# Conditioning sums reduced on VectorE, fewer waits in the band products, own split fused with its shift, in a two-layer retention and pooling trunk

## The chip, the cores and the metric

The program runs on all 8 cores of one Trainium2 chip. Each core computes the output of 128 of the 1024 latent tokens and the cores do not exchange data. The metric is the device time of the slowest core, in microseconds (us).

## The reference, cut to what matters

Two layers over a latent stream `x` (1024 tokens, 1024 channels). Layer 0 mixes tokens by bidirectional retention with 256 context tokens as a prefix, layer 1 by centred average pooling with windows 2, 4, 8 and 16. Each mixer is followed by a SwiGLU channel mixer of 2816 hidden units. Before each of the four sub-layers stands an RMSNorm, and the conditioning vector `c` gives its shift, scale and gate:

```python
sh1, sc1, g1, sh2, sc2, g2 = split(silu(c) @ ada_w[i] + ada_b[i], 6)
h = rmsnorm(x, norm1_w[i]) * (1 + sc1) + sh1
x = x + g1 * mixer(h)
x = x + g2 * swiglu(rmsnorm(x, norm2_w[i]) * (1 + sc2) + sh2, ffn_w_in[i], ffn_w_out[i])
```

`silu(c) @ ada_w` is one row times a matrix of 1024 x 6144 for each of the two layers. That row of 12288 numbers is called the conditioning here. Its first 2048 columns are needed at once, the other 10240 later.

## The kernel before

The work is a fixed sequence of stages, each with its own program for each engine and a barrier at its end. In order: **keys** (`phase_keys`: the first conditioning columns, queries, keys of all tokens, scores and half of the gate), **mix** (`phase_mix`: the rest of the gate, then scores times tokens), **values** (`phase_values`: value projection, group norm, output projection), **hidden and pooling** (`phase_ffn_pool`: SwiGLU of layer 0, pooling of layer 1) and **own** (`phase_own_ffn`: SwiGLU of layer 1 and the final norm). Weight panels come through SP's DMA queue into a ring of five.

**Conditioning sums** (`AdaSums`, L181). The 10240 late columns are cut into ten pairs of 1024 columns. Each pair has 8 tiles (one for each 128 rows of `ada_w`), loaded by POOL's queue into a ring of 4 slots (keys) or 6 slots (mix). Five pairs belong to keys (`ada`), five to mix (`late`). For each tile VectorE adds tile times `c` into a sum of 128 x 1024 (`sum_to`, L211; first tile a multiply at L220, seven multiply-adds at L223). What is left is a sum over the 128 partitions. TensorE does it: `turn` (L226) waits for the eighth step and makes eight products of a 128 x 128 block of the sum with a column of ones (L230), one column of 128 numbers each. Two sum buffers (`SUMS = 2`) let VectorE go on while a pair is turned.

In keys, TensorE goes through 16 units (one key panel each, L954). After every second unit come the scores of one head (`scores`, L877), which wait for the rotated keys (`k_rot`, from VectorE L682). VectorE's list is written out by hand: in unit u it rotates the keys of unit u - 2 (L677, L678, L682), splits weights (L664), weighs the scores (L690) and then does as many conditioning tiles as `UNIT_TILES` says. `turn_pairs` puts each finished pair's turn on TensorE between a unit and its scores. At the end of keys VectorE waits for the fifth turn, adds the bias (L853) and makes a gain (L364).

In mix, TensorE takes `mix(k)` for eight k (L1112), each with 60 products, and turns blocks of `h` for k + 2 (L1091) in between. `mix(k)` waits for the low part that VectorE makes in `split_turned(k)` (L1066). VectorE's list is `split_turned(k)`, then the conditioning tiles of `MIX_TILES[k]` (8, 5, 5, 5, 5, 6, 6). The turns of four late pairs stand ahead of `mix(2)`, `mix(4)`, `mix(6)` and `mix(7)`, that of the fifth in values after the first panel (L1268).

**Band products** (L1537 to L1545). Pooling is done as eight pairs of products: one with 128 rows of a band matrix (L1542), one with the 17 rows left over (L1544). Four waits stand in each pair. VectorE adds each result to `x` (L1465).

**Own split** (L1616 to L1662). The last SwiGLU works in two parts of each number, high and low. For each of 8 blocks VectorE scales (L263), ScalarE adds the shift (L1618) and then copies the result as the high part (L1620), and after all eight scales VectorE subtracts to get the low part (L1657). TensorE does 12 idle products (`keep_busy`, L358) and then starts on the panels (L1731). ScalarE next splits weight panels (L168), and TensorE's first turn of hidden units (L1708) needs the ones that VectorE multiplies at L1670.

## Time and profile before

| | |
|---|---|
| runs | 688.26, 689.59 and 711.66 us, median 689.59 us |
| profiled execution | 691.33 us |
| its span on the slowest core (7) | 689.5 us |
| spans of all cores | 672.2 to 689.5 us |
| busy on core 7: TensorE, VectorE, ScalarE, GpSimd | 656.9, 371.4, 232.1, 83.4 us |
| moved by DMA | 172.24 MB, mean 250 GB/s |

The span goes from the first to the last instruction of one core; the profiled execution's time holds 1.8 us around it. PE is TensorE's products, PEld its weight loads, DVE VectorE, ACT ScalarE, POOL GpSimd, SP SyncE. A 32-bit product is recorded as two products and two loads. `[1.75 <-X]` means that the engine stood idle 1.75 us before and that X ended the wait.

### The profile page before, as it was taken

The numbers are of one execution on the slowest core, as the hardware profiler recorded it, in microseconds if no ns is written. First come the engines' busy times: TensorE is split into PE (matmuls) and PEld (weight loads), VectorE is DVE, ScalarE is ACT, GpSimd is POOL, SyncE is SP. The second block draws the span as 40 slices with busy tenths as digits, with TensorE's granted clock in tenths as the row PEclk, the third lists the DMA queues.
The fourth block names the chain that finished last, engine by engine and source line by source line (L and its number), as shares of the span: only waits on it lengthen the run. The fifth ranks groups of instructions, "written<-read, shape, count | busy, mean of one in ns | idle before, by whom it ended". The sixth has DMA issues, their size and how long they took to land. (4 is left out here: it accounts for less than half of the span.)

```text
span 689.5 us, 10734 instructions; the slowest of 8 cores (672.2 to 689.5 us)
## 1 busy us (share of the span) xinstructions
PE 656.9 (95%) x4418; PEld 609.8 (88%) x4418; DVE 371.4 (54%) x549; ACT 232.1 (34%) x403; POOL 83.4 (12%) x123
## 2 busy tenths in 40 slices
PE   8999989999899899799999999999999999999995
PEld 5479989999899899799999999999999887888884
DVE  3756578878767662587714622000001114789995
ACT  2656624532121051112112203000130003988873
POOL 0000102102222103233200000600050001000000
PEclk9999989999999999889999999999999997999999
DMA  8987987648889859999617788898998793699940
GB/s 241 313 291 211 284 249 200 200 106 261 229 267 274 266 164 295 337 294 304 209 39 255 234 255 259 264 325 259 314 315 284 253 329 149 224 315 331 373 192 31
DMA packets 45985, 172.24 MB, mean 250 GB/s; under 512 B 5744, under 2 KB 7536, under 8 KB 40560
## 3 DMA queue, kind: packets, MB, share of 16 engines
q1 hardware_dynamic: 31696, 124.82, 55.6%
q0 software_dynamic: 11520, 41.95, 19.9%
q10 hardware_dynamic: 2720, 4.79, 2.6%
q8 instruction: 35, 0.57, 0.4%
q14 instruction: 14, 0.11, 0.0%
HBM read 166.22 MB, written 0.52 MB: 242 GB/s over the span
## 5 line engine op out<-in xcount | busy, mean ns | idle before, releaser
L1503 PE MATMUL ps<-ffn_h,raw 128*128 128x144 f32 x704 | 87.2, 286 | 1.8 <-DMA raw<-in_w_hidden 1.8
L1503 PEld LDWEIGHTS ps<-ffn_h,raw 128*128 128x128 f32 x704 | 86.5, 190 | 2.5 <-DMA raw<-in_w_hidden 2.5
L173 DVE TENSOR_TENSOR own_w_lo<-own_raw,own_w_hi 128x1024 fp32r<-128x1024 f32 x61 | 73.2, 1221 | 9.0 <-ACT own_w_hi L168 7.3
L168 ACT ACTIVATE own_w_hi<-own_raw 128x1024 fp32r<-128x1024 f32 x66 | 69.5, 1057 | 8.0 <-PE ps L1749 4.2
L954 PE MATMUL ps<-h_hi,w_key_hi 128*128 128x320 f32 x256 | 60.5, 318 | 2.6 <-DVE h_lo L660 1.8
L954 PE MATMUL ps<-h_lo,w_key_hi 128*128 128x320 f32 x256 | 58.9, 312 | 0.0
L954 PE MATMUL ps<-h_hi,w_key_lo 128*128 128x320 f32 x256 | 58.9, 311 | 0.0
L208 POOL DMA_DIRECT2D ada_ring<-in_ada_rest x40 | 29.0, 726 | 207.3 <-DVE ada_sums L223 102.4
L223 DVE SCALAR_TENSOR_TENSOR late_sums<-late_ring,cs,late_sums 128x1024 f32<-128x1024 f32 x35 | 44.9, 1283 | 15.6 <-DMA late_ring<-in_ada_rest 13.4
L1437 DVE TENSOR_TENSOR ffn_u<-ps,ffn_sa 128x144 f32<-128x144 f32 x22 | 6.8, 308 | 82.1 <-PE ps L1503 82.1
L1112 PE MATMUL ps<-probs_hi,h_turned_hi 128*128 128x288 f32 x160 | 48.9, 306 | 0.5 <-issue 0.5
L223 DVE SCALAR_TENSOR_TENSOR ada_sums<-ada_ring,cs,ada_sums 128x1024 f32<-128x1024 f32 x35 | 44.9, 1284 | 6.4 <-DMA ada_ring<-in_ada_rest 4.4
L1112 PE MATMUL ps<-probs_lo,h_turned_hi 128*128 128x288 f32 x160 | 48.3, 302 | 0.0
L1112 PE MATMUL ps<-probs_hi,h_turned_lo 128*128 128x288 f32 x160 | 48.3, 302 | 0.0
L954 PEld LDWEIGHTS ps<-h_hi,w_key_hi 128*128 128x128 f32 x256 | 43.4, 192 | 3.6 <-issue 1.6
L1515 PEld LDWEIGHTS ps<-ffn_u,raw 128*128 128x128 f32 x352 | 43.5, 190 | 2.5 <-DVE x L1446 2.5
L1515 PE MATMUL ps<-ffn_u,raw 128*128 128x144 f32 x352 | 44.9, 288 | 0.0
L954 PEld LDWEIGHTS ps<-h_lo,w_key_hi 128*128 128x128 f32 x256 | 43.5, 191 | 0.0
L954 PEld LDWEIGHTS ps<-h_hi,w_key_lo 128*128 128x128 f32 x256 | 43.3, 190 | 0.0
L208 POOL DMA_DIRECT2D late_ring<-in_ada_rest x40 | 28.9, 723 | 73.0 <-DVE late_sums L223 41.3
L1731 PE MATMUL ps<-own_w_hi,own_h_hi 128*128 128x512 f32 x88 | 35.5, 403 | 0.0
L1731 PE MATMUL ps<-own_w_hi,own_h_lo 128*128 128x512 f32 x88 | 34.4, 391 | 0.0
(230 smaller groups left out, 1161.3 us busy)
## 6 DMA issues: line engine op xcount, KB each, us to landing
raw<-in_w_mix SPq DMA_DIRECT2D x72, 512.0 KB, 5.0
own_raw<-in_w_own SPq DMA_DIRECT2D x33, 1024.0 KB, 9.4
raw<-in_w_hidden SPq DMA_DIRECT2D x44, 512.0 KB, 5.2
ada_ring<-in_ada_rest POOLq DMA_DIRECT2D x40, 512.0 KB, 7.9
late_ring<-in_ada_rest POOLq DMA_DIRECT2D x40, 512.0 KB, 7.9
raw<-in_w_ffn_out SPq DMA_DIRECT2D x16, 512.0 KB, 5.3
first_halves<-in_ada_first SPq DMA_DIRECT2D x4, 1024.0 KB, 13.7
scratch<-keys ACTq DMA_DIRECT2D x32, 128.0 KB, 6.8
```

The lines of the kernel that those rows point to most:

```text
L168: self.nc.scalar.activation(self.hi[:, p % SPLIT, :], self.raw(p), ACT.Copy).then_inc(self.high, 1)
L173: ops.tensor_tensor(self.lo[:, p % SPLIT, :], self.raw(p), self.hi[:, p % SPLIT, :], ALU.subtract).then_inc(done, 1)
L208: queue.dma_start(self.ring[:, m % self.slots], src).then_inc(self.arrived[m % self.slots], 16)
L223: self.nc.vector.scalar_tensor_tensor(to, src, self.cs[:, k, 0:1], to, ALU.mult, ALU.add).then_inc(self.step, 1)
L954: mm = nc.tensor.matmul(ps[:, 2 * (u % 2) + b, 0:KCOLS], w[:, v % W_RING, t * P:(t + 1) * P], x[:, k, b * KCOLS:(b + 1) * KCOLS], start=k ...
L1112: mm = nc.tensor.matmul(to, left[:, k % 2, js], right[:, hs, j, :], start=j == 0 and n == 0, stop=j == JT - 1 and n == 2)
L1437: nc.vector.tensor_tensor(u[:, i, :], ps[:, (2 * i + 1) % HID_BANKS, 0:n], sa[:, i % 2, :], ALU.mult).then_inc(product, 1)
L1503: mm = nc.tensor.matmul(ps[:, t % HID_BANKS, 0:n], panels.tile(first + t, k), h[:, k, :], start=k == 0, stop=k == KD - 1)
L1515: mm = nc.tensor.matmul(ps[:, HID_BANKS + m % OUT_BANKS, 0:n], panels.tile(i, t - lo), u[:, t, :], start=t == 0, stop=t == IT - 1)
L1731: mm = nc.tensor.matmul(ps[:, i % HID_BANKS, :], tokens[:, k, :], w[:, p % SPLIT, e * 2 * PIECE:(e + 1) * 2 * PIECE], start=k == 0 and n = ...
```

## The change

Three parts. **Folds.** `turn` is gone. When the eighth tile of a pair is summed, VectorE adds over partitions itself as far as it can (`fold`): it reads the sum in 32 x 32 blocks, each turned, and adds along the block, which leaves 32 numbers for each partition, four partial sums for each column. There is one sum buffer instead of two, so the next pair's first tile waits for the fold. After the first value panel TensorE adds the four parts of all ten pairs with four products of 80 columns against a shifted identity (`pick_block`, made by GpSimd at the start). Bias and gain for the first five pairs move from the end of keys to values. **Band products.** The waits are placed once or twice instead of in each pair. **Own split.** ScalarE writes the high part with the shift in one instruction, VectorE makes the low part from the unshifted block in one instruction, and this goes tile by tile between the scales. TensorE does 5 idle products instead of 12.

```diff
-SUMS = 2
+SUMS = 1
+BLOCK = 32
...
             else:
                 dve.wait_ge(self.step, self.steps(m))
                 self.nc.vector.scalar_tensor_tensor(to, src, self.cs[:, k, 0:1], to, ALU.mult, ALU.add).then_inc(self.step, 1)
+            if k == KD - 1:
+                dve.wait_ge(self.step, self.steps(m + 1))
+                self.fold(n)
...
-    def turn(self, pe, n, columns, one):
-        pe.wait_ge(self.step, self.steps((n + 1) * KD))
-        src = self.sums[:, n % SUMS].rearrange("p c n -> p (c n)")
-        for j in range(PAIR // P):
-            mm = self.nc.tensor.matmul(columns[:, j:j + 1], src[:, j * P:(j + 1) * P], one[:, 0:1], start=True, stop=True)
-        mm.then_inc(self.turned, 1)
+    def fold(self, n):
+
+        src = self.sums[:, n % SUMS].rearrange("p c n -> p (c n)").rearrange("p (b s) -> p b s", s=BLOCK)
+        self.nc.vector.tensor_reduce(self.folded[:, self.turns(n), :], src, AXIS.X, ALU.add, apply_transpose=True
+                                     ).then_inc(self.turned, 1)
...
                 c.ada.sum_to(dve, EARLY * KD)
-                dve.wait_ge(c.ada.turned, EARLY)
-                nc.vector.tensor_tensor(c.mod[:, 16:16 + per * EARLY, 0], ada_columns,
-                                        c.vecs[:, V_AB + 16:V_AB + 16 + per * EARLY], ALU.add).then_inc(c.mod_added, 1)
-                dve.wait_ge(c.mod_added, 1)
-                make_gain(nc, c, 1, 0, 4, 0, V_N2)
...
             def _(pool):
+                nc.gpsimd.memset(c.pick[:, :], 0.0).then_inc(picked, 1)
+                pool.wait_ge(c.small_in, 3 * 16)
+                pool.wait_ge(picked, 1)
+                for lo in range(0, P, BLOCK):
+                    nc.gpsimd.tensor_copy(c.pick[lo:lo + BLOCK, P - BLOCK:P], c.ident[lo:lo + BLOCK, lo:lo + BLOCK]).then_inc(picked, 1)
...
-                    if u:
-                        if tiles_by[u - 1] < KD <= tiles_by[u]:
-                            pe.wait_ge(back_rstd, 2)
-                        turn_pairs(tiles_by[u - 1], tiles_by[u])
...
-                        if k >= 2 and pair == 0:
-                            for n in range(sum(MIX_TILES[:k - 1]) // KD, sum(MIX_TILES[:k]) // KD):
-                                c.late.turn(pe, n, c.late_columns[:, per * n:per * (n + 1)], c.one)
...
                     if t == 0:
-                        c.late.turn(pe, LATE - 1, c.late_columns[:, per * (LATE - 1):], c.one)
+                        pe.wait_ge(c.late.turned, EARLY + LATE)
+                        folds = c.folded[:, :, :].rearrange("p n (j m) -> p m (n j)", m=P // BLOCK)
+                        for m in range(P // BLOCK):
+                            mm = nc.tensor.matmul(c.mod_columns, c.pick[:, (P // BLOCK - 1 - m) * BLOCK:][:, 0:P], folds[:, m, :],
+                                                  start=m == 0, stop=m == P // BLOCK - 1)
+                        mm.then_inc(c.late.turned, 1)
...
-                for m in tiles:
+                pe.wait_ge(band_scaled, 1)
+                for i, m in enumerate(tiles):
                     g = m // GROUP
-                    pe.wait_ge(z_copied, g // 2 + 1)
-                    pe.wait_ge(rest_copied, g // 2 + 1)
-                    pe.wait_ge(band_scaled, 1)
+                    if i % (KD // 2) == 0:
+                        pe.wait_ge(z_copied, g // 2 + 1)
+                        pe.wait_ge(rest_copied, g // 2 + 1)
                     nc.tensor.matmul(ps[:, m, 0:OWN], z[:, m * P:(m + 1) * P], band[:, g, :], start=True, stop=False)
-                    pe.wait_ge(rest_scaled, 1)
+                    if i == 0:
+                        pe.wait_ge(rest_scaled, 1)
...
-                    nc.scalar.activation(h[:, k, :], h[:, k, :], ACT.Identity, bias=c.part(1, 3)(k)).then_inc(norm.shifted, 1)
-                    act.wait_ge(norm.shifted, k + 1)
-                    nc.scalar.activation(h_hi[:, k, :], h[:, k, :], ACT.Copy).then_inc(h_high, 1)
+                    nc.scalar.activation(h_hi[:, k, :], h[:, k, :], ACT.Identity, bias=c.part(1, 3)(k)).then_inc(h_high, 1)
...
-                    nc.vector.tensor_tensor(h_lo[:, k, :], h[:, k, :], h_hi[:, k, :], ALU.subtract).then_inc(h_low, 1)
+                    dve.wait_ge(norm.scaled, k + 1)
+                    nc.vector.scalar_tensor_tensor(h_lo[:, k, :], h[:, k, :], c.part(1, 3)(k), h_hi[:, k, :],
+                                                   ALU.add, ALU.subtract).then_inc(h_low, 1)
...
                     norm.dve_scale(nc, x, c.gain[:, 3, :], h, k)
-                for k in range(KD):
-                    low_h(k)
+                    if k:
+                        low_h(k - 1)
+                low_h(KD - 1)
...
-                keep_busy(nc, c, OUT_BANK + 2, 12)
+                keep_busy(nc, c, OUT_BANK + 2, 5)
```

## Rows read from the trace of the kernel before

**Rows 1.** Page, part 1: busy time and share of the span, core 7

```profile
PE 656.9 (95%) x4418; PEld 609.8 (88%) x4418; DVE 371.4 (54%) x549; ACT 232.1 (34%) x403; POOL 83.4 (12%) x123
```

**Rows 2.** Cores: span and mean granted clock of the slowest

```profile
core 7: 689.5 us, clock 0.969
```

**Rows 3.** Waits of PE in three stretches: us in total, times, longest

```profile
PE ps L877 <- DVE keys L682: 4.9, 4, 2.0
...
PE ps L230 <- DVE h_turned_lo L1066: 4.7, 1, 4.7
...
PE ps L1503 <- DMA raw<-in_w_hidden: 1.8, 3, 1.1
```

**Rows 4.** Timeline of PE in keys, core 7: start, us, what

```profile
178.04 0.64 PE L877 MATMUL ps<-q,keys 128*128 128x144 f32 x3 [1.75 <-DVE keys L682]
...
217.45 1.84 PE L230 MATMUL ps<-one,ada_sums 128*128 128x1 f32 x16
219.15 2.70 PE L877 MATMUL ps<-q,keys 128*128 128x144 f32 x20
...
229.70 4.39 PE L877 MATMUL ps<-q,keys 128*128 128x144 f32 x20 [1.97 <-DVE keys L682]
```

**Rows 5.** Timeline of DVE in keys, core 7

```profile
170.22 0.75 DVE L220 TENSOR_SCALAR ada_sums<-ada_ring,cs 128x1024 f32<-128x1024 f32 x1 [1.00 <-DMA ada_ring<-in_ada_rest]
...
216.23 0.69 DVE L682 TENSOR_TENSOR keys<-keys,scratch 128x512 f32<-128x512 f32 x1
...
241.31 1.28 DVE L223 SCALAR_TENSOR_TENSOR ada_sums<-ada_ring,cs,ada_sums 128x1024 f32<-128x1024 f32 x1 [1.36 <-DMA ada_ring<-in_ada_rest]
245.61 0.20 DVE L853 TENSOR_TENSOR mod<-ps,vecs 128x40 f32<-128x40 f32 x1 [3.01 <-PE ps L230]
```

**Rows 6.** Groups by line and form, DVE: busy us, mean ns of one

```profile
L223 DVE SCALAR_TENSOR_TENSOR ada_sums<-ada_ring,cs,ada_sums 128x1024 f32<-128x1024 f32 x35 | 44.9, 1284 | 6.4 <-DMA ada_ring<-in_ada_rest 4.4
...
L1214 DVE RECIPROCAL y_rstd<-y_std 128x144 f32<-128x144 f32 x4 | 4.2, 1048 | 1.1 <-ACT y_std L1169 1.1
...
L220 DVE TENSOR_SCALAR ada_sums<-ada_ring,cs 128x1024 f32<-128x1024 f32 x5 | 3.8, 753 | 2.2 <-DMA ada_ring<-in_ada_rest 2.2
```

**Rows 7.** Timeline of PE and of DVE in one round of keys, core 1

```profile
173.83 2.70 PE L877 MATMUL ps<-q,keys 128*128 128x144 f32 x20
...
172.05 0.68 DVE L682 TENSOR_TENSOR keys<-keys,scratch 128x512 f32<-128x512 f32 x1
```

**Rows 8.** Timeline of PE after the same pause, core 2

```profile
220.59 2.72 PE L877 MATMUL ps<-q,keys 128*128 128x144 f32 x20 [1.97 <-DVE keys L682]
```

**Rows 9.** Timelines of PE and of DVE in mix, core 7

```profile
289.70 3.54 PE L230 MATMUL ps<-one,late_sums 128*128 128x1 f32 x16 [4.65 <-DVE h_turned_lo L1066]
...
354.04 2.20 PE L1268 MATMUL ps<-h,raw 128*128 128x144 f32 x16 [0.76 <-PEq L1022]
...
337.61 1.49 DVE L1066 TENSOR_TENSOR h_turned_lo<-ps,h_turned_hi 128x1280 fp32r<-128x1280 f32 x1
339.01 8.22 DVE L223 SCALAR_TENSOR_TENSOR late_sums<-late_ring,cs,late_sums 128x1024 f32<-128x1024 f32 x6
```

**Rows 10.** Window from mix(3) to the end of the sums: busy, PEclk, DMA, GB/s

```profile
299.00:347.00 48.00, 48.00 (x378) 48.00 (x377) 37.02 (x31) 9.07 (x14) 15.18 (x21) 1.00 0.81 257
```

**Rows 11.** Timeline of PE's weight loads around the band products

```profile
567.54 0.11 PEld L1482 LDWEIGHTS ps<-pool_w,pool_x 128*17 128x17 f32 x2 [0.33 <-issue]
...
581.00 0.55 PEld L1549 LDWEIGHTS ps<-pool_x_sq,ones_d 128*128 128x128 f32 x2
```

**Rows 12.** Timelines of PE, DVE and ACT at the start of own

```profile
584.27 3.32 PE L358 MATMUL ps<-ones_d 128*128 128x128 f32 x24 [0.30 <-PEq L1344]
...
598.13 0.44 PE L1708 MATMUL ps<-ident,own_u 128*128 128x128 f32 x2
...
584.27 2.46 DVE L263 SCALAR_TENSOR_TENSOR own_h<-x,gain,ffn_norm_rstd 128x128 f32<-128x128 f32 x8 [0.61 <-PEq L1344]
...
589.79 3.07 ACT L168 ACTIVATE own_w_hi<-own_raw 128x1024 fp32r<-128x1024 f32 x3
```

More of the change, by code:

```diff
@@ L16 @@
 ALU = mybir.AluOpType
+AXIS = mybir.AxisListType
 ACT = mybir.ActivationFunctionType
@@ L177, with __init__ @@
 class AdaSums:
-    def __init__(self, nc, a, sem, sb, name, first, cs, ring, earlier=None):
+    def __init__(self, nc, a, sem, sb, name, first, cs, ring, folded, earlier=None):
         self.nc, self.a, self.first, self.cs, self.loaded, self.summed = nc, a, first, cs, 0, 0
@@ L185, in __init__ @@
         self.sums = sb(f"{name}_sums", [P, SUMS, 2, CHUNK])
+        self.folded = folded
         if earlier is None:
@@ L242, in __init__ @@
             sem(f"{name}_{s}") for s in ("squared", "mean", "rms", "rstd", "scaled"))
-        self.shifted = sem(f"{name}_shifted") if "ffn" in name else None
+        self.shifted = sem(f"{name}_shifted") if name == "ffn_norm0" else None
     def act_square(self, nc, act, sq, x, k, given):
@@ L295, in build_phases @@
     c.cs = keep("cs", [P, KD, 2])
-    c.one = keep("one", [P, 1])
     c.ident = keep("ident", [P, P])
@@ L312, in build_phases @@
         c.silu_g = sb("silu_g", [P, VT, WIN])
+        c.folded = sb("ada_folded", [P, EARLY + LATE, PAIR // BLOCK])
+        c.pick = sb("pick_block", [P, 2 * P - BLOCK])
         c.h = sb("h", [P, KD, COLS])
@@ L321, in build_phases @@
             c.scratch = sb1("scratch", [P, 3 * LH * P])
-            c.ada = AdaSums(nc, a, sem, sb1, "ada", 0, c.cs, ADA_RING)
+            c.ada = AdaSums(nc, a, sem, sb1, "ada", 0, c.cs, ADA_RING, c.folded)
             c.square_sums = c.scratch[:, 0:HN]
@@ L327, in build_phases @@
             sb1 = scope_sb(values)
-            c.late_columns = c.ps[:, 6, 400:400 + PAIR // P * LATE]
-            c.late = AdaSums(nc, a, sem, sb1, "late", 2 * EARLY, c.cs, LATE_RING, c.ada)
+            c.mod_columns = c.ps[:, 6, 400:400 + PAIR // P * (EARLY + LATE)]
+            c.late = AdaSums(nc, a, sem, sb1, "late", 2 * EARLY, c.cs, LATE_RING, c.folded, c.ada)
             phase_mix(nc, a, sem, scope_sb, c)
@@ L415, in phase_keys @@
         score_mm, probs_done = sem("score_mm"), sem("probs_done")
-        gated = sem("g_silu")
+        c.gated = gated = sem("g_silu")
         tiles_by = [sum(UNIT_TILES[:u]) for u in range(UNITS + 1)]
@@ L427, in phase_keys @@
         HALF = KD // 2
+        picked = sem("pick_block_made")
         half_in = [sem(f"ada_half_in{n}") for n in range(len(halves))]
@@ L445, in by_half @@
             return t[:, :, :].rearrange("p (s j) n -> p s j n", s=HALVES)
-        per = PAIR // P
-        ada_columns = ps[:, COLUMNS, 0:per * EARLY]
         def wait_half(engine, v):
@@ L574, in _ @@
                                      ACT.Silu).then_inc(silu, 1)
-                act.wait_ge(ready, 6)
+                act.wait_ge(ready, 5)
                 warm(nc, c, ACT.Exp)
@@ L745, in _ @@
                 nc.vector.memset(c.eps[:, 1:2], GN_EPS).then_inc(ready, 1)
-                nc.vector.memset(c.one[:, :], 1.0).then_inc(ready, 1)
                 dve.wait_ge(silu, 1)
-                dve.wait_ge(ready, 6)
+                dve.wait_ge(ready, 5)
                 nc.vector.tensor_copy(cw[:, :, 0:2], c.cs[:, :, :]).then_inc(ready, 1)
@@ L883, in spread_tile @@
                     return nc.tensor.matmul(to, inverse[:, half, j:j + 1].broadcast_to([P, P]), c.ident[:, :], start=True, stop=True)
-                def turn_pairs(lo, hi):
-                    for n in range(lo // KD, hi // KD):
-                        c.ada.turn(pe, n, ada_columns[:, per * n:per * (n + 1)], c.one)
                 def turn_row(b):
@@ L900, in _ @@
                 keep_busy(nc, c, COLUMNS, 16)
-                pe.wait_ge(ready, 7)
+                pe.wait_ge(ready, 6)
                 for b in range(FIRST):
@@ L1004, in phase_mix @@
         mix_mm, mixed = sem("mix_mm"), sem("mixed_copied")
-        gated = sem("g_silu_late")
+        gated = c.gated
         BANK = 512
         TURN_BANKS, MIX_BANK = 3, 6
-        per = PAIR // P
         def key_cols(j):
@@ L1099, in mix @@
                         if k == 0:
-                            pe.wait_ge(gated, VT - EARLY_GATES)
+                            pe.wait_ge(gated, VT)
                             pe.wait_ge(p_high, 2 * pair + 2)
@@ L1120, in _ @@
                     if t >= EARLY_GATES + 2:
-                        pe.wait_ge(gated, t - EARLY_GATES - 1)
+                        pe.wait_ge(gated, t - 1)
                     for k in range(KD):
@@ L1143, in phase_values @@
         Y_BANKS, MEAN, VAR = 4, 4, 6
-        per = PAIR // P
         copied, mean_mm, centred, squared, var_mm, rooted, inverted, normed, gated, added = (
@@ L1223, in _ @@
                 sum_tiles(0)
-                dve.wait_ge(c.late.turned, c.late.turns(LATE))
-                at = 16 + per * EARLY
-                nc.vector.tensor_tensor(c.mod[:, at:, 0], c.late_columns, c.vecs[:, V_AB + at:V_ALL], ALU.add
+                dve.wait_ge(c.late.turned, EARLY + LATE + 1)
+                nc.vector.tensor_tensor(c.mod[:, 2 * KD:, 0], c.mod_columns, c.vecs[:, V_AB + 2 * KD:V_ALL], ALU.add
                                         ).then_inc(c.mod_added, 1)
-                dve.wait_ge(c.mod_added, 2)
+                dve.wait_ge(c.mod_added, 1)
+                make_gain(nc, c, 1, 0, 4, 0, V_N2)
                 make_gain(nc, c, 2, 1, 1, 0, V_N1 + 8)
@@ L1256, in variance @@
                     if hd == 0:
-                        pe.wait_ge(c.mod_added, 2)
+                        pe.wait_ge(c.mod_added, 1)
                     if hd >= 2:
```

2 lines of the change are left out of this document (removed).

## The prediction

> **What bounds the kernel now.** I read the busy times first: TensorE has work in 95% of the span, VectorE in 54% [rows 1], so the reader is to see that an instruction taken off TensorE is worth its time unless something else is late at that place. The cores come second: the slowest is core 7, with a mean granted clock of 0.969 [rows 2], so some stretches ran at 1.2 and not 2.4 GHz. Third, TensorE's waits: 4.9 us for rotated keys in the keys stage, one of 4.7 us for VectorE in mix, and only 1.8 us for DMA in the long hidden stage [rows 3]. From values on, then, TensorE sets the pace, and what is won earlier should stay won. Last, I went through the timelines of the stages that the change touches.
>
> **Turns removed in keys.** A turn costs TensorE 1.84 us at full clock [rows 4]; ten of them stand in the trace, so at most 18.4 us go. What replaces one is a fold of 128 x 1024 on VectorE. No such instruction is in the trace. The nearest is a multiply-add over the same elements, 1.28 us; from below bounds it the one-source multiply with 0.75 us, from above the slowest rate per element of any VectorE instruction, the reciprocal with 1048 ns for 144, which for 1024 makes 7.5 us [rows 6]. I take 1.28 us, because the fold reads each number once and adds. The Trainium skill (VectorE: DVE Perf Modes, The perf-mode tier table) lists the reduction in the slowest tier, one element a cycle, which at the page's 0.96 GHz is an estimated 1.07 us plus overhead; no run here shows it, and by it the total below would be about 1 us better.
>
> The five turns of keys don't count alike; what matters is how long VectorE's keys had been ready.
> - First turn (before scores 2): the keys were ready 2 us before the turn began, which I read from the timeline as for scores 6 below. Saved: 1.84 us.
> - Second and third turns (scores 4 and 5): on core 7 TensorE, the turn behind it, still waited 1.75 us for the keys [rows 4]. Without the turn it waits longer; saved: 0. The fold lies in VectorE's own wait for a tile, 1.00 us [rows 5], so it adds only about 0.3 us. On a core without that DMA wait, core 1, the keys are ready at 172.05 + 0.68 = 172.73 and the scores start at 173.83 [rows 7]; with the fold they are ready at 174.0, which is no gain either and 0.2 us of loss.
> - Fourth (scores 6): the turn started at 217.45 and the scores at 219.15 [rows 4], the keys were ready at 216.23 + 0.69 = 216.92 [rows 5]. With the fold that is 218.2. Saved: 0.95 us.
> - Fifth: VectorE's last sum ends at 242.59, then it waits 3.01 us for the turn [rows 5]. With the fold it is done at 243.9, as TensorE's gate products are. Saved: 1.84 us less 0.1 us for ScalarE's last gate, and the bias and gain go too: 1.8 us.
>
> Keys: 1.84 + 0.95 + 1.8 - 0.3 = 4.3 us. The bias and gain moved to values are two VectorE instructions of about 0.2 us, in a list that waits for value panels there: 0. The identity that GpSimd builds at the start precedes its tile loads, which start much later, after the first key panel: 0. Each could cost a few tenths by contention, no more. The waits that the folds add are VectorE's on itself: behind the fold stand its rotations and splits, counted above, and POOL's loads, which wait for the steps and shift by one fold for each pair.
>
> **Turns removed in mix.** Before mix(2) TensorE stands idle 4.65 us for the low part that is queued behind eight late sums, then turns for 3.54 us at low clock [rows 9]. Now a fold is queued in front of the same low part: the wait is 1.28 us longer and the 3.54 us go. Saved: 2.2 us. The turns ahead of mix(4), mix(6) and mix(7) save 3 x 1.84 = 5.5 us if VectorE keeps up. TensorE now ends mix at 354.04 - 0.76 = 353.3 [rows 9] and would end it at 353.3 - 7.7 = 345.6. VectorE's list from the low part's new end on (289.6 + 1.28 = 290.9): five splits of 1.40 us (337.61 to 339.01), 28 multiply-adds at 8.22 / 6 = 1.37, four first tiles at about 0.8 and four folds at 1.28 [rows 6, 9], that is 7.0 + 38.4 + 3.2 + 5.1 = 53.7 us, end at 344.6. The two are now 1 us apart, where VectorE had 6 us of slack (347.23 against 353.3). It also needs its tiles sooner: 26 tiles of 0.52 MB in some 47 us are 290 GB/s, and the DMA engines moved 257 GB/s at a busy share of 0.81 [rows 10], so 317 at most. I take 0.7 us off for tiles that come late: 7.0 us.
>
> **Values.** One turn of 1.84 us goes; four products of 80 columns come, eight records at the turn's 1.84 / 16 = 0.115 us, 0.9 us. Saved: 0.9 us. Their wait is for folds that mix has finished, so nothing stands behind it.
>
> **Band products.** The reader might expect most here, four waits in each of eight pairs. But a weight load behind a wait that has been met (L1549) starts with no gap, while a load of another shape (17 columns after 128, L1482) starts 0.33 us late with no wait in front of it [rows 11]. Band products change shape at each product, and that stays. I take 0. If the waits were the cause, the bound is a gap of 0.33 us at each of eight pairs, 2.6 us, and more where the clock is low: 3.5 us.
>
> **Own split.** ScalarE does 8 instructions instead of 16, but each now has to follow a VectorE list of 16: at 2.46 / 8 = 0.31 us [rows 12] the last scale starts 13 instructions and one stall of 0.3 us after 584.27, at 588.6, and the last high part is ready 0.8 us later, at 589.3. ScalarE's panel splits start then instead of at 589.79 [rows 12]. TensorE starts its panels about 1.4 us earlier, since ten idle records replace the 24 that took 3.32 us, but its first turn of hidden units, at 598.13, hangs on ScalarE and VectorE [rows 12]. So it waits there for what it won. Saved: 0.5 us, with bounds of 0 and 1.4.
>
> **Sum.** 4.3 + 7.0 + 0.9 + 0 + 0.5 = 12.7 us. Off: the new pauses before scores 4 and 5 are about 1.8 us long. After a pause of 1.97 us the scores took 4.39 us on core 7 [rows 4] and 2.72 us on core 2 [rows 8], so such a pause costs 1.7 us in some cases; I count 0.5 us, since core 7 has paid it already. 12.2 us from the profiled execution's 691.3 us (span 689.5 and 1.8 around it) is 679.1; that execution lies 1.7 us above the median of 689.59, and from the median it is 677.4. I forecast 677.5 us. About 2% (13.8 us, to 675.8) is what a measurement of this kernel can tell from no change.
>
> **The rivals.**
> - *As forecast*, TensorE's load goes and VectorE takes over in three places: 677.5, between 672 and 682. Chance 0.57.
> - *More is won*: the waits were what the band products cost (3.5 us), or low clock ends sooner in mix(2) once dense products follow the pause directly (up to 1.7 us). For it: the records of mix(2) are slow for some 5 us after the turn. Against it: the load without a gap behind a met wait [rows 11]. 677.5 - 4.5 = 673. Chance 0.21.
> - *The late sums set mix's end by DMA*: they end at 347.2 as now, a last fold comes on top, so mix ends 2.5 us later than counted; and both new pauses in keys drop the clock, 2 x 1.2 us more. For it: 0.81 of DMA share now [rows 10]. 677.5 + 5 = 682.5. Chance 0.13.
> - *What is won is waited for later*: hidden has 1.8 us of DMA waits [rows 3], which would grow by most of 12 us. Against it: they come in three places of one stage. 687. Chance 0.04.
> - *Slower: a fold is dear.* Its place is VectorE's list in keys and mix. Each us above 1.28 costs about 8.5 us: five folds of mix with 1 us of slack, three rounds and the end of keys. It decides from 1.28 + 12.1 / 8.5 = 2.7 us a fold on. At 4 us: 677.5 + 23 = 700.5; at the upper bound of 7.5 us some 730. For it: nothing in the trace turns blocks. Against: every VectorE row over 1024 elements takes 1.3 us or less [rows 6]. Chance 0.05, of which 0.03 beyond 2%.
>
> **How the numbers follow.** The likeliest case gives 677.5. The range of 669.5 to 686 takes in the second and third cases, and the fold's price from 0.75 to 2.3 us. Faster than 675.8 are most of the second case (0.17) and the lower third of the first (0.15): 0.32. Slower by over 2% is the dear fold: 0.03. The rest is 0.65.
>
> **What would show it.** Ten folds of about 1.28 us, and no L230; waits of TensorE for the keys (L682) longer by 2 to 4 us in total; before mix(2) a pause of about 6 us, and the sums ending within 1.5 us of the last mix product; band products spaced as before; ScalarE's first panel split in own 5 us after the stage starts, and a wait of over 1 us at the first L1708. The forecast is wrong if the folds take over 2 us, if TensorE waits for VectorE at mix(6) or mix(7), or if the band products take over 1 us less in all.

## The result and the profile after

The kernel after the change takes 680.8 us (median of four runs, 680.0 to 681.7), against 688.3 and 689.6 us in the two runs of the kernel before that are compared with them; the ratio is 0.988 with a 95% interval of 0.986 to 0.991, so some 8 us are won, where the prediction said 12. Where a profile shows cores whose granted clock was held down for long stretches whatever the kernel, the means over cores below leave those cores out ("the cores compared"), and whole times of such runs are not compared.

Since the time is that of the slowest of eight cores, the stages are compared core by core. The table has the mean over the eight cores of the two profiled executions, each stage from its first TensorE record to that of the next. The opening up to the first key unit, 65 us in both, is left out:

| stretch | before, us | after, us | won | forecast |
|---|---|---|---|---|
| keys, to the first gate | 149.6 | 149.7 | -0.1 | 2.0 |
| the eight gates of keys | 27.1 | 25.7 | 1.4 | 1.8 |
| late gates and mix | 103.4 | 97.8 | 5.6 | 7.0 |
| values and out | 74.0 | 73.3 | 0.6 | 0.9 |
| hidden, to the first band product | 142.7 | 144.5 | -1.7 | 0 |
| band products to the first own product | 15.2 | 13.6 | 1.6 | 1.4 |
| own from there | 102.2 | 102.5 | -0.3 | -0.9 |

The sum is 7.1 us (679.3 to 672.2 us on average). The hidden stage isn't touched by the change; in the eight runs e1 to e8 described below, which leave it as it is, it took 142.4 to 143.5 us, so its 1.7 us belong to this one execution.

The page, part 1, of the kernel after, against [rows 1]; TensorE has 24 us less work and VectorE 12 us more:

```profile
PE 632.8 (93%) x4252; PEld 584.9 (86%) x4252; DVE 383.4 (56%) x557; ACT 230.1 (34%) x395; POOL 84.4 (12%) x128
```

TensorE's waits, core 7, against [rows 3] (total, times, longest). The wait for keys grew from 4.9 to 6.3 us (on average over the cores from 2.7 to 6.8), and the one before mix(2), 4.65 us with a turn behind it [rows 9], is now 9.5 us. It is put down to "issue" because the profile names no releaser for it; VectorE's low part, shown further down, ends 0.1 us before it does:

```profile
PE ps L1102 <- issue: 10.0, 2, 9.5
PE ps L881 <- DVE keys L687: 6.3, 5, 2.0
PE ps L1497 <- DMA raw<-in_w_hidden: 4.8, 3, 1.9
```

The folds by line and form (busy, mean ns of one): ten, at 1.245 us each.

```profile
L235 DVE TRANSPOSE_TENSOR_REDUCE ada_folded<-ada_sums 128x32 f32<-128x1024 f32 x5 | 6.2, 1245 | 0.2
L235 DVE TRANSPOSE_TENSOR_REDUCE ada_folded<-late_sums 128x32 f32<-128x1024 f32 x5 | 6.2, 1245 | 0.2
```

Core 1 in keys, timeline of TensorE (start, us, what, idle before it). Before, the scores of this core started at 173.83 behind a turn and took 2.70 us [rows 7]; now a pause stands in front of them, and they take 4.4:

```profile
173.98 4.37 PE L881 MATMUL ps<-q,keys 128*128 128x144 f32 x20 [1.98 <-DVE keys L687]
194.41 4.32 PE L881 MATMUL ps<-q,keys 128*128 128x144 f32 x20 [1.97 <-DVE keys L687]
```

VectorE's timeline ahead of the first of them shows why: tile, fold, three tiles, and only then the two products of the rotation, a low part of weights and the sum that the scores wait for (L687).

```profile
165.32 1.28 DVE L226 SCALAR_TENSOR_TENSOR ada_sums<-ada_ring,cs,ada_sums 128x1024 f32<-128x1024 f32 x1
166.63 1.25 DVE L235 TRANSPOSE_TENSOR_REDUCE ada_folded<-ada_sums 128x32 f32<-128x1024 f32 x1
167.99 0.75 DVE L223 TENSOR_SCALAR ada_sums<-ada_ring,cs 128x1024 f32<-128x1024 f32 x1
168.84 2.68 DVE L226 SCALAR_TENSOR_TENSOR ada_sums<-ada_ring,cs,ada_sums 128x1024 f32<-128x1024 f32 x2
171.44 0.69 DVE L682 TENSOR_TENSOR keys<-keys,cos_col 128x512 f32<-128x512 f32 x1
...
173.24 0.69 DVE L687 TENSOR_TENSOR keys<-keys,scratch 128x512 f32<-128x512 f32 x1
```

The clock behind such a pause, as a window of core 7 (the column before the last two is the granted clock): 0.50, which is 1.2 GHz, then full speed again.

```profile
175.90:179.30 3.40, 3.40 (x16) 3.40 (x16) 0.74 (x2) 0.14 (x1) 0.00 (x0) 0.50 1.01 350
179.30:190.00 10.70, 10.70 (x75) 10.70 (x74) 10.35 (x12) 1.86 (x3) 3.39 (x5) 1.00 0.79 228
```

On the eight cores the mean pauses before scores 4 and 5 are 1.98 and 1.96 us, and the scores take 4.16 and 4.26 us; before, both sets took 2.91 us on average, and only core 7 was slow there.

Mix, core 7, VectorE's timeline. Each of the first eight late tiles is waited for, the first for 11.6 us; the eighth sum ends at 286.4, then come its fold and the low part that mix(2) needs:

```profile
263.11 0.76 DVE L223 TENSOR_SCALAR late_sums<-late_ring,cs 128x1024 f32<-128x1024 f32 x1 [11.62 <-DMA late_ring<-in_ada_rest]
...
270.25 1.28 DVE L226 SCALAR_TENSOR_TENSOR late_sums<-late_ring,cs,late_sums 128x1024 f32<-128x1024 f32 x1 [3.33 <-DMA late_ring<-in_ada_rest]
...
285.09 1.28 DVE L226 SCALAR_TENSOR_TENSOR late_sums<-late_ring,cs,late_sums 128x1024 f32<-128x1024 f32 x1 [1.69 <-DMA late_ring<-in_ada_rest]
286.41 1.25 DVE L235 TRANSPOSE_TENSOR_REDUCE ada_folded<-late_sums 128x32 f32<-128x1024 f32 x1
287.57 1.45 DVE L1059 TENSOR_TENSOR h_turned_lo<-ps,h_turned_hi 128x1280 fp32r<-128x1280 f32 x1
```

On average over the cores TensorE stands idle for 6.7 us before mix(2). Some expectations below count 7.8 us, with the 1.1 us in which it turns blocks of `h` between mix(1) and this pause.

TensorE around this pause and at the end of mix, with VectorE's last fold between the two: the last mix product starts at 342.53, the fold ends at 343.67, and the first product of values starts 0.3 us later.

```profile
289.13 0.58 PE L1102 MATMUL ps<-probs_hi,h_turned_hi 128*128 128x288 f32 x1 [9.48 <-issue]
...
342.53 0.29 PE L1102 MATMUL ps<-probs_hi,h_turned_lo 128*128 128x288 f32 x1
343.99 2.20 PE L1257 MATMUL ps<-h,raw 128*128 128x144 f32 x16 [1.16 <-PEq L1015]
```

```profile
342.42 1.25 DVE L235 TRANSPOSE_TENSOR_REDUCE ada_folded<-late_sums 128x32 f32<-128x1024 f32 x1
```

Windows of core 7, late gates, the time to mix(2), the rest of mix (the last two columns are the DMA share and GB/s; see [rows 10]). While the gates run, the DMA engines are 0.59 busy, then full, and the tiles come late:

```profile
244.00:261.00 17.00, 16.75 (x135) 16.38 (x133) 7.49 (x5) 6.57 (x12) 4.32 (x6) 1.00 0.59 163
261.00:289.00 28.00, 18.36 (x140) 18.16 (x140) 12.35 (x11) 4.19 (x7) 5.78 (x8) 0.87 0.99 304
289.00:344.00 55.00, 53.71 (x401) 53.54 (x401) 50.44 (x42) 9.94 (x17) 18.79 (x26) 0.97 0.87 265
```

### The profile page after: what moved, and what is told of

Its sections match the earlier page's. It is cut to its first block and busy times, and to the rows that moved or that the text cites. A ratio compares the mean times of both kernels' runs of the same rounds, so it can differ in the third digit from the quotient of the medians.

```text
span 679.9 us, 10407 instructions; the slowest of 8 cores (663.8 to 679.9 us)
## 1 busy us (share of the span) xinstructions
PE 632.8 (93%) x4252; PEld 584.9 (86%) x4252; DVE 383.4 (56%) x557; ACT 230.1 (34%) x395; POOL 84.4 (12%) x128
## 5 line engine op out<-in xcount | busy, mean ns | idle before, releaser
L226 DVE SCALAR_TENSOR_TENSOR late_sums<-late_ring,cs,late_sums 128x1024 f32<-128x1024 f32 x35 | 44.9, 1284 | 17.3 <-DMA late_ring<-in_ada_rest 15.2
L954 PEld LDWEIGHTS ps<-h_lo,w_key_hi 128*128 128x128 f32 x256 | 43.8, 192 | 0.0
L1102 PEld LDWEIGHTS ps<-probs_hi,h_turned_hi 128*128 128x128 f32 x160 | 30.6, 192 | 10.4 <-issue 10.4
```

The source lines that it names most:

```text
L226: self.nc.vector.scalar_tensor_tensor(to, src, self.cs[:, k, 0:1], to, ALU.mult, ALU.add).then_inc(self.step, 1)
L954: mm = nc.tensor.matmul(ps[:, 2 * (u % 2) + b, 0:KCOLS], w[:, v % W_RING, t * P:(t + 1) * P], x[:, k, b * KCOLS:(b + 1) * KCOLS], start=k ...
L1102: mm = nc.tensor.matmul(to, left[:, k % 2, js], right[:, hs, j, :], start=j == 0 and n == 0, stop=j == JT - 1 and n == 2)
```

## The experiments

**The pauses in keys.** The theory after the first comparison: in keys the gain was lost because fold and tiles stand in VectorE's list ahead of the rotations for scores 4 and 5, and the pause that takes the turn's place lets the clock fall. Two runs take this apart: one moves a tile out of the way, the other fills the pause and leaves the list alone.

```diff
-UNIT_TILES = (0, 0, 1, 4, 1, 1, 2, 0) + (3, 3, 4, 3, 4, 3, 3, 3)
+UNIT_TILES = (0, 0, 1, 4, 1, 1, 2, 0) + (3, 3, 3, 4, 3, 4, 3, 3)
```

> Theory: the pauses of 1.98 us before scores 4 and 5 come from VectorE's list. The units ahead of these rotations hold four tiles and a fold, so one tile less there (1.28 us) shortens each pause to about 0.7 us, and TensorE's clock holds through the scores (2.7 instead of 4.4 us). Keys then lasts 2 x (1.28 + 1.65) = 5.9 us less than the 149.7 us that it takes on a core on average, and the kernel takes about 675.5 us instead of 680.8. Rival: 1.98 us is the fixed latency of copy, swap and rotation, as before scores 7, where nothing else is queued; then the pauses stay, and the time is 680.8 us.

Run e1: ratio to before 0.984 (0.981 to 0.987), after has 0.988. The pauses fell to 0.64 and 0.96 us as the theory says, and the scores took 2.7 us. But keys took 148.8 us and not 143.8: on core 1 TensorE now waits in the unit behind for the low part of the weights, which the tile has been put in front of.

```profile
PE ps L881 <- DVE keys L687: 2.5, 3, 1.0
PE ps L954 <- DVE w_key_lo L669: 2.0, 1, 2.0
```

So the rival of a fixed latency falls, but moving the tile doesn't help either: VectorE's list in these rounds is full, and what leaves one place is late at the next.

```diff
+                    if u in (11, 13):
+                        keep_busy(nc, c, COLUMNS, 13)
                     if u >= 3 and u % 2:
                         scores((u - 3) // 2)
```

> Theory: of what the two pauses cost, the larger part is the clock. Thirteen idle products of 0.138 us fill 1.8 us of each pause; the scores behind it take 2.7 us instead of 4.4, keys 3.3 us less (146.4 us on average over the cores), and the kernel 677.5 us. Rival: the clock falls for another reason, the scores stay at 4.4 us and the time at 680.8 us. If the idle products themselves come late, the scores start up to 0.2 us later each.

Run e2: 674.8 us, ratio 0.983 (0.980 to 0.986). The scores took 2.62 us on all cores, so the clock is what made them slow. Keys took 148.0 us, 1.3 less than the 149.3 of the five profiles that have no edit there (after, e3, e4, e6, e7), not 3.3 less: thirteen idle products are 26 records and take 3.06 us, not 1.8, longer than the pause. With eight of them, before scores 4, 5 and 7 (the edit is shown against e2):

```diff
-                        keep_busy(nc, c, COLUMNS, 13)
+                        keep_busy(nc, c, COLUMNS, 8)
...
                     if t == 2:
+                        keep_busy(nc, c, COLUMNS, 8)
                         scores(SCORE_SETS - 1)
```

> Eight idle products of 0.235 us (not thirteen, which took 3.06 us in the pauses of 1.98 and gave back 1.0 us at each) before scores 4, 5 and 7. Theory: each of the pauses before scores 4 and 5 then costs no more than its 1.98 us, 1.9 us less than in after, and the clock holds behind scores 7 on the cores where it fell, up to 1.7 us: keys and its gates together last 4 to 5 us less than the 174.9 us they take on average in after, 676 us in all. Rival: what is won comes to late tiles and loads that are not there yet, and mix grows by as much: 679 us.

Run e8: 671.5, 672.7 and 676.1 us beside 685.3 of before. Timeline of core 1, TensorE: the idle products end 0.2 us before the keys are ready.

```profile
169.03 1.95 PE L364 MATMUL ps<-ones_d 128*128 128x128 f32 x16
171.18 2.72 PE L881 MATMUL ps<-q,keys 128*128 128x144 f32 x20 [0.20 <-DVE keys L687]
```

From the end of key unit 11 to the first gate, the stretch that holds scores 4, 5 and 6, the cores took on average 41.6 us before, 43.8 after, and 40.9 here. So the low clock behind the pauses cost 2.9 us in after, of the 3.3 (e2) to 3.8 (e8) that the theories forecast. Keys and gates together took 172.2 us, 2.7 less than the 174.9 that the expectation starts from and not 4 to 5: in the profiles without idle products the clock falls behind some of these pauses only, least often before scores 7 (counts in the last section).

**The parts costed at nothing or little.** The band edit undone, all else as after (the four waits stand in front of each pair again):

```diff
-                pe.wait_ge(band_scaled, 1)
                 for i, m in enumerate(tiles):
                     g = m // GROUP
-                    if i % (KD // 2) == 0:
-                        pe.wait_ge(z_copied, g // 2 + 1)
-                        pe.wait_ge(rest_copied, g // 2 + 1)
+                    pe.wait_ge(z_copied, g // 2 + 1)
+                    pe.wait_ge(rest_copied, g // 2 + 1)
+                    pe.wait_ge(band_scaled, 1)
...
```

> The waits of before stand in front of every band product again, all else as after. Theory: waits that have been met cost nothing, the pairs still start 0.83 us apart, and the time stays at 680.8 us within 0.7. Rival: each pair loses 0.33 us by them, 2.6 us in all, more where the clock is low: pairs 1.16 us apart, 683.4 us.

Run e3: 678.0 us, ratio 0.986 (0.982 to 0.989): no slower than after. Pairs of band products (L1536 and L1538), timeline of core 2: 0.83 us from pair to pair at full clock, with the waits, as without them (and 1.45 us at half clock in both).

```profile
553.52 0.49 PE L1536 MATMUL ps<-pool_band,pool_z 128*128 128x128 f32 x2
553.94 0.48 PE L1538 MATMUL ps<-pool_band_rest,pool_z_rest 17*128 17x128 f32 x2
554.35 0.49 PE L1536 MATMUL ps<-pool_band,pool_z 128*128 128x128 f32 x2
```

The own edit undone (two ScalarE instructions for each tile, the low parts behind all scales, twelve idle products):

```diff
-                    nc.scalar.activation(h_hi[:, k, :], h[:, k, :], ACT.Identity, bias=c.part(1, 3)(k)).then_inc(h_high, 1)
+                    nc.scalar.activation(h[:, k, :], h[:, k, :], ACT.Identity, bias=c.part(1, 3)(k)).then_inc(norm.shifted, 1)
+                    act.wait_ge(norm.shifted, k + 1)
+                    nc.scalar.activation(h_hi[:, k, :], h[:, k, :], ACT.Copy).then_inc(h_high, 1)
...
-                keep_busy(nc, c, OUT_BANK + 2, 5)
+                keep_busy(nc, c, OUT_BANK + 2, 12)
```

> The own stage of before (shift and split as two instructions, low parts behind all scales, twelve idle products), all else as after. Theory, from the two profiles by stage: the part from the last norm to the first own product takes 5.9 us again instead of 4.4, the units 64.8 instead of 65.3, the rest 37.5 instead of 37.2, so the time is 1.2 us more, 682.0 us. As predicted: 0.5 us more, 681.3 us. Rival: TensorE waits at the first turned units for what it won, and the time is the same, 680.8 us.

Run e4: 678.6 us, ratio 0.990 (0.987 to 0.993), which by itself can't be told from after. From the first band product to the end it took 117.4 us, against 116.1 in after and 116.3 to 116.8 in e1, e2, e3 and e8, so the edit is worth 0.6 to 1.3 us. Most comes from idle products: with them, the stretch from the first norm product to the first own product took 5.8 us here and 4.4 in after; the units then lose 0.5 us of it to the wait for ScalarE and VectorE.

**What a us of fold costs.** Each fold done twice, the first result thrown away:

```diff
...
+        self.nc.vector.tensor_reduce(self.spare[:, self.turns(n), :], src, AXIS.X, ALU.add, apply_transpose=True)
         self.nc.vector.tensor_reduce(self.folded[:, self.turns(n), :], src, AXIS.X, ALU.add, apply_transpose=True
                                      ).then_inc(self.turned, 1)
```

> Every fold is done twice, the second result thrown away, so each costs 1.25 us more of VectorE and nothing else changes. As predicted, 8.5 us for each us of fold: 10.6 us more, 691 us where after takes 680.8 (a ratio to before of about 1.004). Rival: in mix VectorE waits 15 us for tiles and the second fold hides in those waits, so only the two folds ahead of scores 4 and 5, the last one of keys and the one ahead of mix(2) count, 4 x 1.25 = 5 us: 686 us, ratio 0.996.

Run e5: 686.7 us in one run, where the kernel before took 685.3 in one beside it: what the change won is gone. By stage, keys took 154.6 us (149.3 without the edit), its gates 27.0 (25.6 in the same five profiles), late gates and mix 100.1 (97.5, mean of after, e3 and e4), values and out 74.7 (73.3): 10.7 us more in all where 10.6 were forecast, and the rival's sum of 5 us falls. The parts did not come out as counted, so that the sum fits so well is luck: at 1.25 us a fold the prediction's price puts 5.2 us on mix (five folds less 1 us of slack) and 5.0 on keys with its gates. Keys and gates paid 6.7, mix 2.6, and values 1.4, where the first products are slow behind the longer pause (13 of them take 3.40 us below, 16 took 2.20 in after). Why mix paid so little stays open: the rival has the second folds hide in VectorE's waits for tiles, but the first eight late tiles are waited for 20.8 us on average, hardly less than the 20.7 to 22.4 of after, e1 to e4 and e8. At the end of mix on core 5 TensorE waits 2.56 us for the pair of folds:

```profile
340.10 1.25 DVE L235 TRANSPOSE_TENSOR_REDUCE spare_folds<-late_sums 128x32 f32<-128x1024 f32 x1
341.27 1.20 DVE L236 TRANSPOSE_TENSOR_REDUCE ada_folded<-late_sums 128x32 f32<-128x1024 f32 x1
```

```profile
342.79 3.40 PE L1259 MATMUL ps<-h,raw 128*128 128x144 f32 x13 [2.56 <-PEq L1017]
```

**What holds mix(2) up.** Two runs bring the late tiles sooner, one by an earlier start, one by taking other loads out of their way.

```diff
-                pool.wait_ge(c.panels.done, G0 + VT - 4)
+                pool.wait_ge(c.panels.done, G0 + EARLY_GATES)
```

> The late tiles' loads start with the mix stage instead of after gate 12, some 8 us sooner, on DMA engines that are busy for 0.59 of that time. Theory: the pause before mix(2), 9.0 us on the slowest core, is the eighth late tile's arrival and not VectorE's work, so it shrinks by 4 us or more and mix, 80 us on average over the cores, takes 76 us: 676 us instead of 680.8. Rival: the loads of the gate panels lose what the tiles win, or VectorE's list sets the end of mix anyway; the time stays at 680.8 us.

Run e6: 670.6 and 673.0 us beside 685.3 of before. The pause before mix(2) is gone on all cores. On five of the six cores compared mix takes 71.3 us: TensorE waits for nothing in it. Late gates and mix together took 93.8 us against 97.8, since the late gates went from 17.6 to 22.2 us: TensorE waits there for gate panels, and for ScalarE behind them. Core 4, waits from the gates to the end of mix:

```profile
PE ps L1113 <- DMA raw<-in_w_mix: 2.3, 2, 1.9
PE ps L1113 <- ACT silu_g L1042: 1.5, 1, 1.5
PE ps L1257 <- PEq L1015: 0.8, 1, 0.8
```

```diff
+                c.panels.load_to(sp, END_KEYS)
+                sp.wait_ge(c.late.step, c.late.steps(8))
                 c.panels.load_to(sp, END_KEYS + RING)
```

> The first five value panels and the residual, 3.2 MB that nobody needs before the values stage, are loaded after the eighth late tile has been summed instead of beside the late tiles. Theory: at some 300 GB/s they take the tiles 8 to 10 us of the time before mix(2); the pause shrinks by about that, and mix takes 74 to 76 us instead of 80. Rival: tiles behind the eighth, which are in flight in the ring of six, take the share that the panels leave; the pause shrinks by 3 us or less.

Run e7: 675.5 us. Late gates and mix took 95.1 us, 2.2 less than in e3 and e4. The pause before mix(2) is gone on all cores, so the panels were what held its tiles up, as the theory says, and the rival's reason falls. But the loss has moved, and mix took 77.4 us where the theory has 74 to 76: a pause of 2.8 to 5.0 us on the six cores compared (mean 3.9) now stands before mix(4), and on five of the six the last fold ends 0.6 to 1.1 us behind TensorE's last mix product. On core 5 the panels and the residual are issued from 271 to 276 us and have landed by 298, beside the tiles that mix(4) waits for:

```profile
299.92 0.58 PE L1104 MATMUL ps<-probs_hi,h_turned_hi 128*128 128x288 f32 x1 [5.00 <-issue]
```

That left open whether TensorE's pause can be won back without more DMA. Only the order of VectorE's list changed:

```diff
-MIX_TILES = (0, 8, 5, 5, 5, 5, 6, 6)
+MIX_TILES = (0, 6, 5, 5, 6, 6, 6, 6)
```

> Only the order of VectorE's list is changed: six late tiles ahead of the low part for mix(2) instead of eight, so the fold falls behind it too. Theory A: the pause before mix(2) is where the gain of that turn went, and TensorE's time alone sets the end of mix; the pause shrinks from 7.8 to about 2 us and mix with the late gates takes 92 us instead of 97.5. Theory B: the late list, by its tiles' arrival, ends with TensorE's last mix product in after (0.4 to 2 us ahead of it on seven cores, 0.9 us behind on the slowest), so TensorE only gets its products done sooner and then waits for the last fold; mix with the late gates takes 96 to 97.5 us and values starts 0.3 us behind the last fold.

Run g2: on the four cores compared late gates and mix took 96.2 us, the sum of theory B. TensorE, sooner with mix(2) (mean pause 1.8 us over all cores), waits later instead: for 1.9 to 2.4 us before mix(7) on all eight cores, 2.1 us on core 2. There values starts at 334.3, 0.3 us behind the last fold, as theory B says; on the other three cores compared the last fold ends 0.4 us ahead of the last mix product. TensorE's waits from the late gates on and VectorE's last fold, core 2:

```profile
PE ps L1102 <- issue: 3.5, 3, 2.1
```

```profile
332.73 1.25 DVE L235 TRANSPOSE_TENSOR_REDUCE ada_folded<-late_sums 128x32 f32<-128x1024 f32 x1
```

**Versions with several edits.** Three put value panels and residual behind the thirtieth late tile, along with eight idle products and an earlier start (f1, the last edit below), six tiles first (f2, as in g2) or both (f3).

```diff
+                c.panels.load_to(sp, END_KEYS)
+                sp.wait_ge(c.late.step, c.late.steps(30))
                 c.panels.load_to(sp, END_KEYS + RING)
...
-                pool.wait_ge(c.panels.done, G0 + VT - 4)
+                pool.wait_ge(c.panels.done, G0 + VT - 6)
```

> Eight idle products in the pauses of keys; late loads after gate 10 instead of 12; the five value panels and the residual behind the thirtieth late tile. Theory: with tiles 4.5 us sooner and 3.2 MB out of their way mix waits for nothing (71.3 us, as where the loads started with the stage), the late gates lose 1 to 2 us of the 4.4 that they lost there, so both together take 91 us instead of 97: 6 us less than the 674.4 us with idle products alone, 668 us. Rival: the values stage waits for its panels, which come at the last moment, and the time is 674 us.

> Eight idle products in the pauses of keys; the late loads after gate 12, as in after; value panels and residual behind the thirtieth late tile; six late tiles ahead of the low part for mix(2) instead of eight, so its fold comes later too. Theory: the late gates stay at 17.8 us, the low part needs two tiles and a fold less, mix takes 72 to 73 us: 668 us. Rival: the list of VectorE is as long as before, its last tile lands after TensorE's last mix product, and the values stage waits 3 to 5 us for the folds: 672 us.

> All of the two runs beside it together. Theory: mix 71.3 us with room, late gates 19 us; if the tiles were what was missing there is nothing left to win over the better of the two: 668 us. Rival: the late loads start too soon for the gates and it is 1 to 2 us worse than the version that starts them after gate 12.

Read by stage, on the cores compared the pause before mix(2) was gone in all three, and all lost it again at the end of the stage, where TensorE waited 7 to 11 us. In f3 (core 5) the panels are issued at 305 to 309, beside the last ten late tiles; the sums of the last five wait 1.3 to 2.7 us each, and the last fold ends 8.6 us behind TensorE's last mix product:

```profile
325.57 1.28 DVE L226 SCALAR_TENSOR_TENSOR late_sums<-late_ring,cs,late_sums 128x1024 f32<-128x1024 f32 x1 [2.60 <-DMA late_ring<-in_ada_rest]
...
329.52 1.25 DVE L235 TRANSPOSE_TENSOR_REDUCE ada_folded<-late_sums 128x32 f32<-128x1024 f32 x1
```

```profile
331.09 3.22 PE L1262 MATMUL ps<-h,raw 128*128 128x144 f32 x12 [8.91 <-PEq L1018]
```

So the theories fall, and f2's rival named the loser at half its size: the late tiles, from which the delayed panels now take the end instead of the beginning (in e7 it was the middle). Two versions without that delay, idle products with the late loads from the stage's start (the edits of e8 and e6: g1, and once more as g4) and after gate 10 (the edit of e8 and the last two lines above: g3):

> Late loads from the start of the mix stage and eight idle products in the pauses of keys, nothing else changed against after. Theory: the two gains have different places and add, 2 to 3 us in keys and 4 us in the late gates and mix together (94 us instead of 97.5): 669 to 671 us where the pauses alone gave 674.4 and the loads alone 670.6 and 673.0. Rival: TensorE that is sooner in keys meets gate panels and late tiles that are not there yet, the late gates take over 24 us, and the time stays at 672 us or more.

> Idle products in the pauses of keys, late loads after gate 10: between after (gate 12) and the start of the stage. Theory: tiles and gate panels share one supply, so what the late gates get back of the 4 us (19 instead of 22 us) the late list loses at the end; mix takes 73 to 75 us, both together 93 to 94 as with the start of the stage, 669 to 671 us. Rival: the gates' loss and the tiles' gain have different bounds, and a start in between has both: 18.5 and 71.5 us, 90 together, 667 us.

In g1 the four cores compared took 146.0 us for keys and 93.3 for late gates and mix (149.3 and 97.5 without the two edits), so the gains add. In g3 the late gates took 18.4 to 22.0 us and mix 71.6 to 74.3 on the six cores compared; g4 gave a mix of 71.3 us on its four once more. For g4 a ratio of 0.974 to 0.976 was expected, which stays untested. Then g3's kernel again:

> The kernel with idle products in the pauses and late loads after gate 10 once more. In g3_gate_10, on the cores whose clock stayed undisturbed, the late gates and mix took 90 to 93 us together against 97.5 in after. Theory: 6 us less in mix and 2 to 3 in keys than after: 672 us, or a ratio to before of 0.975. Rival: the slowest core's DMA waits in hidden take part of it, 675 us and 0.981.

Run g5: 667.4, 668.3 and 668.3 us; ratio 0.972 (0.964 to 0.979), below the interval of after. Keys takes 146.7 us, late gates and mix 93.2. This is faster than both kernels, than after by some 12 us. The rival, that waits in hidden take part of it, isn't seen: 142.8 us. At its end of mix the list of VectorE is last again; on seven of eight cores the last fold ends 0.7 to 1.1 us behind the last mix product.

The kernel after once more, beside f1 to f3 (run f0):

> The kernel after the change once more, on the chip of the three runs beside it: a ratio to before of 0.988, and by stage again a pause before mix(2) of 7 to 8 us on average and scores 4 and 5 of 4.2 us behind pauses of 2.0 us.

On the four cores compared mix took 77.9 to 80.3 us. TensorE's mean pause before mix(2) was 5.4 us, 6.5 as the expectation counts, so less than the 7 to 8 expected. The clock fell behind six of the eight pauses before scores 4 and 5, and the scores took 3.8 and 3.9 us on average. The ratio stays untested.

## What held of the prediction, and which of its steps failed

The direction and the range held. Of 12.2 us forecast 8 came, and two terms, each 2 us short, account for the difference: the low clock behind the new pauses of keys, counted at 0.5 us, and the pause before mix(2), read as VectorE's own list where it is the late tiles' arrival. What the other terms missed, either way, nearly cancels, which is luck. The third rival, with a chance of 0.13, named the first of the two (both pauses drop the clock, 2.4 us more), and its 682.5 us lies nearer to the measured 680.8 than the forecast; its other half, that the sums set mix's end, came true on core 7 alone.

- *First turn, last turn of keys.* From unit 7 to unit 11 the cores won 1.78 us (forecast 1.84). The gates won 1.4 (1.8), but 0.6 of it is the clock, which the forecast did not count: behind the pause before scores 7 it fell on four cores before and on one after. The other 0.8 is less than half of the forecast, since on four cores VectorE's last tile now waits 3.9 to 4.5 us for DMA.
- *Second and third turn: the step that failed.* The forecast took core 7, the slowest, for all: "I count 0.5 us, since core 7 has paid it already". It had, but the other seven had not, and on the core that was cited beside it [rows 7] the turn's 1.84 us was cover: TensorE worked until the keys came, and its clock held. After, 15 of the 16 pauses on the eight cores were followed by half clock. The stretch from unit 11 to the first gate was to win 0.15 us and lost 2.2; e8, which fills the pauses, wins 0.7 there, so the loss is the clock. With the clock held, the two rounds are still some 0.45 us longer each than before on the cores where the turn was cover. Nor is the slowest core a fixed one: it was core 7, 0, 2 and 4 in the four runs of after.
- *Mix(2): the second step that failed.* Forecast 2.2 us, from a low part "queued behind eight late sums" on VectorE; got 0.3: pause and turn together took 7.1 us on average before, and the pause alone takes 6.7 after (5.7 to 6.1 in e3, e4 and e8, which have the same mix). The eight sums wait for their tiles, 21.0 us on average over the cores before and 22.4 after, so TensorE's earlier arrival is waited for; in e6, which sends the tiles sooner, they wait 8.8 us and the pause is gone. The trace of the kernel before has these waits already (VectorE, core 7: us in total, times, longest), and the prediction put down 0.7 us for late tiles only behind mix(2):

```profile
DVE late_sums L223 <- DMA late_ring<-in_ada_rest: 13.4, 9, 4.0
DVE late_sums L220 <- DMA late_ring<-in_ada_rest: 10.8, 3, 9.6
```

- *Three turns of mix.* Without that pause, late gates and mix won 5.3 us (forecast 5.5 less 0.7). That sums and products would end within 1.5 us of each other came true on six cores, and within 2 on the others: the sums end 0.5 to 2 us ahead on seven and 0.8 behind on core 7. This is the bound that g2 and g5 run into.
- *Fold.* 1.245 us, taken at 1.28. By the Trainium skill (VectorE: DVE Perf Modes, The perf-mode tier table), which has the reduction in the slowest tier, the estimate was 1.07 us plus overhead; the trace agrees if the overhead is 0.18 us. The price of a dear fold, 8.5 us for each us, was right as a sum: e5 paid 10.7 for 1.2 us on each, though not in the places counted. At 2.45 us a fold the change is worth nothing by e5's one run, close to the 2.7 us from which the rival was to decide.
- *Values.* 0.6 us (0.9): the new products took 1.31 us instead of 0.9.
- *Band.* 0, and e3 shows that the waits cost nothing.
- *Own.* 1 us (0.5, bounds 0 and 1.4). The wait at the first turned units was forecast as over 1 us and is 0.7 on core 7; ScalarE's first panel split came 4.6 us after the stage's start (5 forecast).
- *Hidden.* The rival that won time is waited for there isn't borne out. In the profile of after the stage's DMA waits are longer (2.8 us on average over the cores, 1.4 before), but in e1 to e8 they are 1.5 to 2.3, and in g5, which arrives soonest, 1.5; the stage takes the same in e5, which arrives as late as before, and in e6.

## What to carry to other kernels

Work that stands in front of a wait is cover: before counting a removed instruction as won, look at what was behind it on every core, not on the slowest one alone, and ask whether the pause that takes its place costs the clock. Where a stage has a list that waits for data at each step, taking time off the other engine moves the wait to that list's next end; what paid here was to start its loads sooner (e6, g5), while other loads put behind some of its tiles only held up the tiles after them (e7, f1 to f3). A doubled instruction is a cheap way to measure what a new one costs in its place, if the cost is then read stage by stage.

## What the runs showed of the hardware

- A reduction over transposed 32 x 32 blocks, 128 x 1024 fp32 in one VectorE instruction, took 1.245 us, no more than a multiply-add over the same elements (1.284).
- Pauses of nearly the same length had different results for the clock: in the profile of after, 15 of 16 pauses of some 1.98 us before scores 4 and 5 were followed by a granted clock of 0.50 (1.2 GHz), and one of eight pauses of 1.97 us before scores 7 was. Other executions differ: in after, e3, e4, e6 and e7 together, of the pauses of 1.9 to 2.05 us it was 22 of 34 before scores 4, 28 of 29 before scores 5 and 15 of 36 before scores 7, and before the change 4 of 8 before scores 7. Why they differ stays open.
- An idle product of 128 columns is two records here, 0.12 us each at full clock; a count of idle products read from a number of records is twice too high.
